# Second tile's norm from fp32 columns, a store tile for each weight piece, and a later hand-over of stored slots

**Trace summary.** One profiled execution on the slowest core, in us unless ns is written; L12 is line 12 of the kernel. 1 busy time (PEld: TensorE's weight loads), 2 busy tenths in 40 slices (PEclk: granted clock), 3 DMA queues, 4 the chain that ended last, 5 costly groups with the idle time before them and its releaser, 6 DMA issues.

```text
span 1409.3 us, 29940 instructions; the slowest of 8 cores (1390.4 to 1409.3 us)
## 1 busy us (share of the span) xinstructions
PE 1354.9 (96%) x7330; PEld 658.0 (47%) x7330; DVE 1053.4 (75%) x1927; ACT 918.5 (65%) x1679; POOL 366.0 (26%) x757
## 2 busy tenths in 40 slices
PE   6899999899999999989999999999999999999996
PEld 2344444444454444444444444454444544444442
DVE  5578888677788776787767887678787787777655
ACT  4677776666676766666765666766666766667732
POOL 4144345332333323223222121121102111101110
PEclk9999999999999999999999999999999999999998
DMA  9997989997999879997799657764367643445351
GB/s 189 181 159 119 181 137 183 175 183 155 192 183 175 188 149 210 183 200 178 185 216 246 153 145 217 202 187 136 110 186 177 187 136 106 143 157 166 99 194 60
DMA packets 115798, 237.03 MB, mean 168 GB/s; under 512 B 12976, under 2 KB 13104, under 8 KB 115632
## 3 DMA queue, kind: packets, MB, share of 16 engines
q0 software_dynamic: 46368, 84.43, 40.8%
q1 hardware_dynamic: 69120, 150.42, 34.1%
q10 hardware_dynamic: 144, 0.26, 0.0%
HBM read 283.56 MB, written 35.91 MB: 227 GB/s over the span
## 4 chain that ended last, share of the span: by engine, by line
PE 81%; DMA 9%; issue 3%; DVE 3%; POOL 2%; ACT 2%; DVEq 0%; ACTq 0%; SPq 0%; POOLq 0%
PE PS L414 60%; PE PS L409 7%; PE PS L412 7%; DMA WR<-wpk 4%; DMA wbf<-WF 2%; PE PS L432 2%; DMA WF<-wpk 1%; PE PS L486 1%; PE PS L475 1%; PE PS L442 1%; PE PS L472 1%; PE PS L454 1%; PE PS L463 1%; POOL WF L1460 1%; POOL WR L1460 0%
## 5 line engine op out<-in xcount | busy, mean ns | idle before, releaser
L414 PE MATMUL PS<-HT,WF 128*128 128x512 bf16 x3392 | 782.3, 380 | 2.6 <-DMA WF<-wpk 2.6
L414 PEld LDWEIGHTS PS<-HT,WF 128*128 128x128 bf16 x3392 | 325.7, 98 | 362.2 <-issue 8.8
L1460 POOL DMA_DIRECT2D WF<-wpk x277 | 154.4, 564 | 372.1 <-PE PS L414 256.2
L684 ACT ACTIVATE KTT<-PS 128x512 bf16<-128x512 bf16 x64 | 38.2, 596 | 189.3 <-PE PS L442 189.3
L1021 DVE SCALAR_TENSOR_TENSOR XC<-XA,PAR,XC 128x512 f32<-128x512 f32 x192 | 135.8, 748 | 0.2 <-DVE MSK L1196 0.2
L1502 POOL TENSOR_SCALAR SMALL<-SMALL 128x4 f32<-128x4 f32 (+1 forms) x101 | 26.3, 261 | 416.3 <-DVE SMALL L1120 322.4
L1120 DVE TENSOR_REDUCE SMALL<-JNK 128x4 f32<-128x512 f32 x64 | 43.8, 684 | 109.8 <-ACT JNK L711 109.8
L412 PE MATMUL PS<-WR,GB 128*128 128x512 bf16 x512 | 114.5, 382 | 8.6 <-DMA WR<-wpk 4.6
L414 PE MATMUL PS<-SG,WF 128*128 128x512 bf16 x512 | 113.1, 379 | 0.0
L414 PE MATMUL PS<-SGB,WF 128*128 128x512 bf16 x512 | 112.9, 379 | 0.0
L1504 POOL TENSOR_TENSOR SMALL<-SMALL,NHALF 128x4 f32<-128x4 f32 (+1 forms) x101 | 98.1, 971 | 15.0
(11 more groups left out here) (137 smaller groups left out, 2240.2 us busy)
## 6 DMA issues: line engine op xcount, KB each, us to landing
WF<-wbf SPq DMA_DIRECT2D x307, 256.0 KB, 3.6
WF<-wpk POOLq DMA_DIRECT2D x277, 256.0 KB, 9.7
XR<-x SPq DMA_DIRECT2D x58, 512.0 KB, 8.2
wbf<-WF SPq DMA_DIRECT2D x73, 256.0 KB, 7.6
y<-XR SPq DMA_DIRECT2D x30, 512.0 KB, 4.2
HT<-xt POOLq DMA_DIRECT2D x28, 256.0 KB, 8.6
WR<-wpk POOLq DMA_DIRECT2D x15, 256.0 KB, 23.7
GA<-xt SPq DMA_DIRECT2D x2, 512.0 KB, 6.2
```

Source lines behind the costliest of these rows:

```text
L414: ins = pe.matmul(ps[:, :], W[0][:, k * 128:(k + 1) * 128], src, start=k == 0, stop=k == 7)
L1460: pool.dma_start(out=W[:, :], in_=dram["wpk"][p["k"]]).then_inc(sem, 16)
```

**Old kernel.**

| | before |
|---|---|
| time, median of 3 runs | 1409.87 us (1407.03 to 1410.57) |
| profiled execution | 1410.83 us |
| its span on the slowest core (core 4) | 1409.3 us |
| spans of the 8 cores | 1390.4 to 1409.3 us |
| busy: PE / DVE / ACT / POOL | 1354.9 / 1053.4 / 918.5 / 366.0 us |
| casting queue (software_dynamic), share of the 16 DMA engines | 40.8% |
| hardware queue (hardware_dynamic), share | 34.1% |
| weight loads: WF<-wpk (cast) / WF<-wbf | 277 / 307 |
| stores wbf<-WF | 73 |

**Computes.**

```python
h = rms_norm(x, norm_g[l])
z = h @ w_in[l]                                  # (B,S,8192)
xa, ga, q, f_pre, i_in, gb, gm = jnp.split(z, SPLITS, axis=-1)
# branch A: conv -> RG-LRU, times silu gate
xa = causal_depthwise_conv(xa, conv_w[l], conv_b[l])
ya = rg_lru(xa, rg_wx[l], rg_bx[l], rg_wa[l], rg_ba[l], rg_lambda[l]) * jax.nn.silu(ga)
out_a = ya @ proj_a[l]
# branch B: HGRN2, chunks of 64
f = lb + (1.0 - lb) * jax.nn.sigmoid(f_pre)
o = hgrn2_chunked(heads(silu(q)), heads(1.0 - f), heads(i_in), heads(jnp.log(f)))
yb = rms_norm(o, hg_norm_g[l]).reshape(bsz, s, HG_WIDTH) * jax.nn.silu(gb)
out_b = yb @ proj_b[l]
g_a, g_b = jnp.split(jax.nn.sigmoid(gm + b_merge[l]), N_BRANCH, axis=-1)
x = x + (g_a * out_a + g_b * out_b) @ w_out[l]
return rms_norm(x, final_norm_g)
```

**Patch.** Four things change together. (1) The second tile's norm is made from its fp32 columns: they are loaded into XF as its parts come free, ScalarE squares them, VectorE adds, two fp32 matmuls with ones sum over partitions, and the norm reads XF. Its rows and its cast columns are no longer loaded. The first tile's merge-gate groups move from chunks 0 to 3 to chunks 2 and 3. (2) STORE is a table with a tile for each piece; 9 means never. (3) The three single kept pieces are others, and each kept part has its own lead. (4) A stored piece's slot counts as free three places after its last use. The places of the small work on all engines are set anew.

```diff
+STORE_LAG = 3
-KEPT_PARTS = [..., [PIDX["q", 0]], [PIDX["f", 0]], [PIDX["q", 1]]]
+KEPT_ALONE = (("xa", 5), ("f", 0), ("xa", 1))
+KEPT_LEAD = (46, 72, 16, 18, 48, 66)
-PLAN = (3, 3, 0, 4, 2, 4, 3, 1, 4, 2, 3, 4, 3, 4, 2, 3)
+STORED_IN = {
+    "xa": (2, 4, 9, 2, 0, 3, 4, 4),
+    "q": (5, 5, 0, 0, 3, 3, 2, 3),
+    "f": (2, 9, 1, 3, 0, 3, 3, 3),
+    "ga": (0, 4, 9, 1, 2, 2, 3, 9),
+    "gb": (3, 4, 2, 0, 3, 3, 4, 5),
+    "gma": (0, 0, 4, 5, 4, 3, 3, 3),
+    "gmb": (9, 1, 1, 1, 3, 5, 2, 3),
+    "pa": (4, 2, 4, 4, 4, 3, 9, 3),
+    "pb": (4, 5, 4, 2, 1, 3, 2, 2),
+    "i": (5, 9, 0, 2, 3, 0, 1, 2),
...
-        if 0 <= c < 4:
-            s += first[4 * c:4 * c + 4]
+        if c in (2, 3):
+            s += first[8 * (c - 2):8 * (c - 2) + 4]
...
+        if c in (2, 3):
+            n += first[8 * (c - 2) + 4:8 * (c - 2) + 8]
...
+def free_at(p):
+    return p["last"] + (STORE_LAG if p["store"] else 0)
...
-    seq = [("s", 1, j) for j in range(4)]
+    seq = []
...
+            def ones_next(h):
+                pe.wait_ge(s.sxn, 3 * h + 3)
+                pe.matmul(PS[7][:, :], ONF[:, :], XR[2 * h][:, 0:TT], start=h == 0, stop=h == 1).then_inc(s.ones, 1)
...
+            def squares_next(g):
+                act.wait_ge(s.xf[g], 32)
+                if g == 3:
+                    act.wait_ge(s.sxn, 3)
+                act.activation(XR[(0, 1, 2, 1)[g]][:, :], XF[g][:, :], AF.Square).then_inc(s.sx, 1)
+            def norm_next():
+                act.wait_ge(s.ones, 7)
+                act.wait_ge(s.ht, 8)
+                act.wait_ge(s.evd, EVD["xa", 0, RAW - 1])
+                act.activation(RB[:, :], PS[7][:, :], AF.Ln, bias=EPSC[:, 0:1], scale=1.0 / D).then_inc(s.sxa, 1)
+                act.wait_ge(s.sxa, 2)
+                act.activation(RB[:, :], RB[:, :], AF.Exp, scale=-0.5).then_inc(s.rb, 1)
...
+                    if c == 0 and k == 5:
+                        squares_next(0)
+                        squares_next(1)
+                        squares_next(2)
+                        squares_next(3)
...
+            def squares_sum(g):
+                X = XR[(0, 1, 2, 1)[g]]
+                dve.wait_ge(s.sx, 5 + g)
+                dve.tensor_tensor(X[:, 0:TT], X[:, 0:TT], X[:, TT:D], ALU.add).then_inc(s.sxn, 1)
+                if g % 2:
+                    Y = XR[g - 1]
+                    dve.wait_ge(s.sxn, 3 * (g // 2) + 2)
+                    dve.tensor_tensor(Y[:, 0:TT], Y[:, 0:TT], X[:, 0:TT], ALU.add).then_inc(s.sxn, 1)
...
+                if t == 1:
+                    dve.wait_ge(s.dense, RAW)
+                    dve.scalar_tensor_tensor(H[:, k, :], XF[k // 2][:, (k % 2) * TT:(k % 2 + 1) * TT], par(P_NG + k), RB[:, :], ALU.mult, ALU.mult).then_inc(s.ht, 1)
+                    return
...
+            def x_next(g):
+                sp.wait_ge(s.ht, 2 * g + 2)
+                sp.dma_start(out=XF[g].rearrange("p (c t) -> p c t", c=2), in_=dram["xt"][1, :, 2 * g:2 * g + 2, :]).then_inc(s.xf[g], 16)
...
-    _at = _p["before"]["last"] if _p["before"] is not None else -1
+    _at = free_at(_p["before"]) if _p["before"] is not None else -1
     if _p["ring"] != "F":
-        _at = _p["first"] - 16
+        _at = _p["first"] - KEPT_LEAD[PART_OF[_p["k"]]]
```

More of the change, by code:

```diff
@@ L575, in pe_program @@
                         outputs(prev[1])
+                    if cur and c >= 31 and k == 11:
+                        gates(cur[1], 1)
                     if prev and c < 4 and k == 11:
@@ L854, in act_program @@
                         state_in(prev[1], 3)
+                    if ph == 1 and 1 <= t < NTILES - 1 and 4 <= c < 31 and k == 10:
+                        row_sums(t + 1, 2)
                     if cur and 4 <= c < 31 and k == 10:
@@ L899, in act_program @@
+                    if c == 35 and k == 14:
+                        last_sums(3, 0)
                     if cur and c < 4 and k == 15:
                         mult_sq(cur[1])
+                    if cur and c >= 31 and k == 15:
+                        mult_ln(cur[1])
+                    if cur and c < 4 and k == 15:
+                        decay_k(cur[0])
+                    if cur and c >= 31 and k == 15:
+                        decay_k(cur[0])
                     if cur and c >= 4 and k == 15:
@@ L913, in act_program @@
+                    if cur and c < 4 and k == 16:
+                        decay_g(cur[0])
                     if c == 31 and k == 16:
@@ L1292, in dve_program @@
                         norm_o(prev[0])
-                    if ph == 3 and 0 <= t < NTILES - 1 and 4 <= c < 31 and k == 6:
-                        norm_x(t + 1, 5)
+                    if c == 0 and k == 6:
+                        squares_sum(3)
+                    if ph == 1 and 0 <= t < NTILES - 1 and c < 4 and k == 6:
+                        norm_x(t + 1, 1)
+                    if prev and c < 4 and k == 6:
+                        out_a(prev[0])
+                    if ph == 0 and 2 <= t < NTILES and 4 <= c < 31 and k == 6:
+                        rows(t - 2, 3)
                     if cur and c < 4 and k == 6:
@@ L1298, in dve_program @@
                         sums_o(prev[0])
-                        out_a(prev[0])
-                    if ph == 0 and 2 <= t < NTILES and 4 <= c < 31 and k == 6:
-                        rows(t - 2, 3)
                     if prev and c >= 31 and k == 7:
                         state(prev[1], 0)
+                    if c == 32 and k == 7:
+                        rows(NTILES - 2, 2)
+                    if ph == 1 and 0 <= t < NTILES - 1 and c < 4 and k == 7:
+                        norm_x(t + 1, 2)
@@ L1340, in dve_program @@
                         state(prev[1], 3)
+                    if cur and c >= 31 and k == 9:
+                        gate_x(cur[0])
+                    if prev and c >= 4 and k == 9:
+                        out_b(prev[0])
+                    if prev and 4 <= c < 31 and k == 9:
+                        out_a(prev[1])
+                    if prev and c < 4 and k == 9:
+                        out_b(prev[0])
                     if ph == 2 and 0 <= t < NTILES - 1 and 4 <= c < 31 and k == 10:
@@ L1367, in dve_program @@
                         sum_f(cur[0])
-                    if cur and c >= 31 and k == 11:
-                        gate_x(cur[1])
+                    if prev and c >= 31 and k == 11:
+                        sums_o(prev[1])
                     if cur and c < 4 and k == 12:
                         sum_f(cur[1])
-                    if cur and c >= 4 and k == 12:
+                    if prev and c < 4 and k == 12:
+                        sums_o(prev[1])
+                    if cur and c < 4 and k == 12:
+                        marks_f(cur[0])
+                    if c == 32 and k == 12:
+                        rows(NTILES - 2, 3)
+                    if cur and 4 <= c < 31 and k == 12:
                         sum_f(cur[0])
-                    if prev and c >= 4 and k == 12:
+                    if cur and c >= 31 and k == 12:
+                        sum_f(cur[0])
+                    if prev and 4 <= c < 31 and k == 12:
                         norm_o(prev[1])
@@ L1395, in dve_program @@
                         norm_o(prev[1])
-                    if cur and c < 4 and k == 14:
+                    if cur and c < 4 and k == 15:
                         center_f(cur[1])
@@ L1410, in dve_program @@
                         scale_q(cur[0])
+                    if prev and c < 4 and k == 16:
+                        out_b(prev[1])
+                    if cur and c >= 31 and k == 16:
+                        scale_q(cur[0])
+                        input_h(cur[0])
                     if cur and c < 4 and k == 16:
                         scan_h(cur[0])
+                    if cur and c >= 31 and k == 16:
+                        gate_x(cur[1])
+                    if cur and c < 4 and k == 16:
                         scale_k(cur[0])
@@ L1583, in pool_program @@
-                    if ph == 1 and 1 <= t < NTILES - 1 and 4 <= c < 31 and k == 11:
+                    if prev and c >= 31 and k == 11:
+                        roots_o(prev[1])
+                    if c == 31 and k == 11:
+                        roots_out(NTILES - 2, 0)
+                    if prev and 4 <= c < 31 and k == 12:
+                        roots_o(prev[1])
+                    if cur and c < 4 and k == 12:
+                        keep_b(cur[0])
+                    if c == 34 and k == 12:
+                        roots_out(NTILES - 1, 0)
@@ L1602, in pool_program @@
+                    if nxt and 4 <= c < 31 and k == 15:
+                        halo_in(nxt[1])
+                    if cur and 4 <= c < 31 and k == 16:
+                        keep_h(cur[0])
+                    if c == 31 and k == 16:
+                        roots_out(NTILES - 2, 1)
+                    if cur and c >= 31 and k == 16:
                         keep_h(cur[0])
                         keep_h(cur[1])
```

(44 more changed lines are left out.)

646 lines of the change are left out of this document (309 added, 337 removed), and 1 row of the table STORED_IN.

**Effect.** The kernel now needs 0.66% less time.

The changed kernel took 1401.42 us (median of 5 runs, against 1410.57 us for the kernel before beside it). The ratio to the kernel before is 0.9934, with a 95% interval of 0.9909 to 0.9959: faster by 0.66%, about 9 us.

What follows compares the result with a forecast made beforehand. The prediction took the kernel as bound by TensorE wherever its inputs are there, with gains only where that rate is missed. Its terms, 4 + 4 + 2 - 1 = 9 us, led from 1409.9 to 1401 us, range 1391 to 1411.

Steps and rivals of the forecast that it cites:

- the relief of the DMA engines: Start: the second tile's columns skip the casting queue, saving about 7 us of DMA; some 4 us reach the end.
- the lead of the kept w_out pieces: L412: TensorE waited 4.6 us; asking for one half 72 places ahead instead of 16 should return about 4 us.
- the store table: Takes 15 casting loads out of tiles 1 to 3, puts 26 into tiles 4 to 7; worth 1 to 2 us.
- new fp32 matmuls: The second tile's norm: two longer fp32 matmuls cost 1 us.
- TensorE loses only where inputs are late, at the start and from 200 to 300 us.: TensorE-bound where inputs are there; about 12 us lost from 30 to 60 us, 93.27 us busy from 200 to 300.
- strongest way to slower: Chunk 0: ScalarE reaches squares before columns land, TensorE stands some 10 us, small waits per chunk: 1416 us; slower: 0.13.
- The new places are worth nothing net.: Whole kernel: the reordered small work is worth about nothing net.

**Why the prediction came out right in its time, and where its steps were wrong.**

The forecast was 1401 us, from 1409.9, and the kernel took 1401.42 us. That the sum came out right was luck: of its terms (4 us for the relief of the DMA engines, 4 for the lead of the kept w_out pieces, 2 for the store table, -1 for new fp32 matmuls) the first had the wrong sign, the third was right neither in size nor in reason, and the largest source of the gain, the late roots, had no term. The steps:

**"TensorE loses only where inputs are late, at the start and from 200 to 300 us."** Half true. On the slowest core of the kernel before, the stretch from the first proj_a matmul to the last took 1187.6 us, and only 1170.9 to 1174.3 us on the four early cores. Of the 16.7 us between the slowest and the fastest core 6.3 lie in the second tile, around the wait for the kept w_out pieces at 277 us, which the forecast had; 9.7 lie in the fourth and fifth tile, between 519 and 863 us, where it named no loss. The page before shows the slowest core alone; spans of 1390.4 to 1409.3 us beside it said that half of the cores do the same work 15 us sooner, and that was not followed up.

**The main cause of the measured gain is the weight ring's schedule: GpSimd no longer stands at a load whose slot is still being stored while a root that TensorE needs waits behind it.** On the slowest core GpSimd waited 70.2 us for stores before and 9.8 us after. Of the waits before, one of 8.19 us held back the root of the head norm, and TensorE stood 3.96 us behind it; another, of 14.74 us, cost it 2.22 us. These two stand behind 9.7 us of the slowest core's delay. The other part of the ring's gain is the kept half of w_out, asked for earlier: a wait of 4.6 us and 6.3 us of delay. With only the ring's changes (store table, kept pieces, leads, lag) and the old norm and places, the ratio was 0.9941, beside 0.9934 for the whole change; the middle stretch was 1172.8 to 1174.1 us on all cores. With the old store table and no lag put back into the changed kernel, everything else kept, the ratio was 1.0034, and TensorE stood up to 6.8 us at a time behind late roots.

By tile, from the first proj_a matmul of one tile to that of the next (the last column to the start of the last one), in us:

| kernel, core | second tile | third | fourth | fifth | rest |
|---|---|---|---|---|---|
| before, fastest core | 162.9 | 167.4 | 167.5 | 166.9 | 506.2 |
| before, slowest core | 169.2 | 167.5 | 173.2 | 170.9 | 506.8 |
| before with the later hand-over alone, slowest core | 168.7 | 167.4 | 167.8 | 166.9 | 506.2 |
| before with the lead of w_out alone, slowest core | 163.0 | 167.4 | 173.8 | 172.9 | 506.3 |
| before with the store table alone, slowest core | 163.2 | 167.5 | 174.6 | 166.8 | 506.3 |
| before with table, kept pieces and leads, no lag, core 1 | 162.9 | 167.5 | 167.4 | 166.8 | 506.3 |
| changed kernel, slowest core | 162.8 | 167.2 | 172.2 | 166.9 | 506.7 |
| changed kernel with the old table and no lag, slowest core | 162.7 | 167.3 | 174.7 | 176.6 | 506.7 |

The later hand-over alone takes away the delay of the fourth and fifth tile and leaves that of the second; the lead alone does the opposite.

**"The store table is worth 1 to 2 us."** This term failed, in size and in reason. It was priced by the 15 casting loads that it takes out of tiles 1 to 3. What it changes is which loads stand behind a store in an in-order program. In the changed kernel without lag it was worth 1% (0.9937 against 1.0034), about 14 us: with the old table back, the first proj_a started at a mean of 193.8 us instead of 185.7 (a store in SyncE's program held back the fourth load of columns), and the middle took 1177.1 to 1188.0 us instead of 1170.5 to 1170.7. In the kernel before, alone, it was worth nothing (1.0004): it shortened the middle of the slowest core from 1187.6 to 1178.4 us (the delays of the second and fifth tile went, that of the fourth stayed), put a wait of 5.85 us for a store before the second tile's roots and made the wait for the kept pieces of i longer, so that the first proj_a came at 191.0 us. The two cancelled.

**The later hand-over of a stored slot** had no term in the forecast. Alone it took the ratio to 0.9968, and TensorE's waits for late head norms fell to 2.9 us on all cores. Beside the new table, pieces and leads it brings nothing that the ratios show: without it the changed kernel kept 0.9937, the kernel before with the ring's other changes 0.9938. The hand-over on one side and the table with pieces and leads on the other cure the same stalls, so their gains do not add.

**"The DMA relief of the second tile's norm brings 4 us."** This failed, with the wrong sign. The casting queue's share of the first 120 us did fall, from 84.2% to 71.8%, but the first proj_a matmul starts at a mean of 186.4 us instead of 181.4: 5 us later. ScalarE reached the squares before their columns had landed, stood 0.62, 2.34 and 2.55 us between them with the gates behind, and TensorE stood 5.0 us for the sums, its granted clock 0.77 from 30 to 60 us instead of 0.94. The forecast had named this, ScalarE at squares whose columns have not landed, as its strongest way to slower, at 10 us; it cost half of that. With the same transfers and the squares, sums and matmuls with ones six to eight places later the first proj_a started at 183.0 us: 3.4 of the 5 us were the place. The rest may be the columns' transfers in front of the weights (TensorE then waited up to 6.1 us for a weight); that was not separated. The two fp32 matmuls with ones, a term of 1 us, took 2.05 and 1.91 us in the changed kernel (core 2), while the granted clock of 30 to 60 us was 0.77, and 1.02 us each at the later place (core 0).

**"The lead of the kept w_out pieces returns 4 us."** The wait went, on every core. On the slowest core it was worth more than its length: 4.6 us of waiting, 6.3 us of the second tile. But alone it gave 0.9986 (0.9973 to 1.0), about 2 us of 4, since the cores that set the time were held by the other stall. And the store table alone, at the old lead, brought the same wait down to 0.6 us at most, so the gain of the second tile has two sufficient causes in the change.

**"The new places are worth nothing net."** They, and the norm, are worth +5 us at the start and -2.1 us after the last proj_a (37.7 against 39.8 us). In the middle they are worth -1.4 us in the mean beside the ring's change with the lag, and -0.2 us without it (1170.6 against 1170.8 us). Net nothing, as the ratios of the ring alone and the whole change say. Which place gave the 2.1 us at the end was not isolated.

So the forecast's 4 + 4 + 2 - 1 was -5 (start), about +12 (middle, with the lead's wait inside) and +2 (end), in us gained. What stays open is how the gain of the fourth tile divides between table, leads and kept pieces: the table alone left this delay, the three together without the lag took it away, the table was taken back only together with the lag, and the kept pieces were not tried alone.

The step that would have led there is the one that the Trainium skill gives on its page "Perfetto Trace Analysis", section "Optimization Strategy": take the gaps on the engine of interest and follow each to the semaphore and the instruction that update it. Here the gap at the transpose of ONB led in three steps to a store.

**What to carry to other kernels.**

In a program that an engine runs in order, the price of a prefetch is what stands behind it when its slot isn't free: look for a DMA wait on the engine that issues loads, and for the small result that follows it there. Where several cores do the same work, compare their spans first, and cut an early and a late core at common marks: what differs between them is waiting, and it can be worth more than any term in the slowest core's page. A wait in front of a small result is a loss only where the result then comes later than it is needed. Two cures for the same stall don't add, and a cure that moves the wait ahead of another result can be worth nothing.

**What the runs showed of the hardware.**

A store of 256 KB from SBUF to DRAM, whose median from issue to landing is 7.6 us before and 7.7 us after, took 16.65 us in the chain around 598 us of the kernel before and 19.04 us in that of the changed kernel, at a DMA share of 1.02 in both stretches.

A stall of TensorE cost more than its length. On core 4 of the kernel before it stood 3.96 us at 598 us; in the 10 us from 600 us, right behind it, the granted clock was 0.83, between stretches of 10 us at 1.00, and this tile took 5.7 us longer than on core 0. The same was seen at 770 us: a stall of 2.22 us, 0.83 in the 10 us from 770 us, and 4.0 us for the tile.
